# Retention: the cross term of the sample queries from rounded halves, and an earlier fetch of the samples' rows

### What is the reference?

```python
def step(s, inp):                       # per head; c = 128 for the prompt, 8 for the samples
    qc, kc, vc, lac = inp
    cum = jnp.cumsum(lac, axis=1)
    ...
    decay = jnp.exp(jnp.where(mask, diff, -jnp.inf))
    scores = jnp.einsum('bihd,bjhd->bhij', qc, kc) * decay
    intra = jnp.einsum('bhij,bjhe->bihe', scores, vc)
    cross = jnp.einsum('bihd,bhde->bihe', qc, s) * jnp.exp(cum)[..., None]
    tail = jnp.exp(cum[:, -1:, :] - cum)
    s_new = jnp.exp(cum[:, -1, :])[..., None, None] * s + jnp.einsum('bjhd,bjh,bjhe->bhde', kc, tail, vc)
    return s_new, intra + cross
```

### What was edited?

The cross term is done in float32r. The incoming state is rounded by ScalarE (`s_hi`), and VectorE takes the rest (`s_lo`); both lie in the last two blocks of the weights' high half, which are filled at the end of the phase. The rounded queries and their rest both stand in one stationary tile of 128 columns (rest in one half of the columns, rounded in the other), so that two passes, one with `s_hi` and one with `s_lo`, give all four products; the two halves of the result are added by the small matmul that puts the cross term into the output, whose right side becomes `pairs` (two stacked identities). The queries' spreading moves from GpSimd copies to one ScalarE copy and one GpSimd subtraction. The samples' q, k and v rows of head h+1 are loaded in chunk 2 of head h; their gates are loaded where all of them were before.

```diff
-        qm = sb(ctx, "r_qm", [P, NK, DB * NS], F32)
+        step = 2 * NS + NS // DB
+        qm = sb(ctx, "r_qm", [P, NK, DB * step + NS], F32R)
+        s_hi, s_lo = (spare[:, i, :].rearrange("p (k v) -> p k v", k=NK) for i in range(2))
-        crs = sb(ctx, "r_crs", [NS, RDV], F32)
+        crs = sb(ctx, "r_crs", [P, RDV], F32)
+        pairs = sb(ctx, "r_pairs", [P, NS], F32)
...
                 def load_samples(h):
-                    held(sp, q["gated"], 9 * h + B, passed)
+                    n = 9 * h - 6
+                    held(sp, q["v_ev"], n + B, passed)
+                    held(sp, q["k_ev"], n + B, passed)
+                    held(sp, q["sc_ev"], n + B, passed)
+                    held(sp, q["q_own"], h + B, passed)
                     for dst, src, m in ((qs[:, :, :], qT, NK), (kks[:, :, 0, :], kT, NK), (kks[:, :, 1, :], kT, NK),
-                                        (vvs[:, :, 0, :], vT, NV), (vvs[:, :, 1, :], vT, NV), (gs[:, :, :], gT, NV)):
+                                        (vvs[:, :, 0, :], vT, NV), (vvs[:, :, 1, :], vT, NV)):
...
+                def load_gates(h):
+                    held(sp, q["gated"], 9 * h + B, passed)
+                    rows = gT[bass.ds(h * RDV, RDV), SEQ:T]
+                    sp.dma_start(gs[:, :, :], rows.rearrange("(k p) t -> p k t", p=P)).then_inc(gates_in, 16)
...
+                        if c == 2 and more:
+                            load_samples(h + 1)
                     if more:
                         load_state(h + 1, 1, 8 * h + NCH)
-                        load_samples(h + 1)
+                        load_gates(h + 1)
...
                 def sample(h, c):
                     s = c % 2
-                    qm_cols = qm[:, :, :].rearrange("p k t -> p (k t)")
-                    pe.wait_ge(q[f"sin{s}"], 16 * (4 * h + c // 2 + 1) + B)
-                    ks = range(NK) if c < NCH - 1 else range(NK)[::-1]
-                    for k in ks:
-                        at = (k * DB + c) * NS
-                        cols = qm_cols[:, at:min(at + P, NK * DB * NS)]
-                        nc.tensor.matmul(cr_ps[0:cols.shape[1], :], cols, s_in[:, s, k, :],
-                                         start=(c == 0 and k == 0), stop=(c == NCH - 1 and k == 0))
+                    pe.wait_ge(q["s_lo"], 8 * h + c + 1 + B)
+                    for k in range(NK):
+                        for part in (s_hi, s_lo):
+                            last = nc.tensor.matmul(cr_ps[:, :], qm[:, k, c * P:(c + 1) * P], part[:, k, :],
+                                                    start=(c == 0 and k == 0 and part is s_hi),
+                                                    stop=(c == NCH - 1 and k == NK - 1 and part is s_lo))
+                    last.then_inc(q["cr_mm"], 1)
...
-                        last = nc.tensor.matmul(y_ps[:, p, 0:NS], crs[:, cols], ident[0:NS, 0:NS], start=False, stop=True)
+                        last = nc.tensor.matmul(y_ps[:, p, 0:NS], crs[:, cols], pairs[:, :], start=False, stop=True)
...
+                def state_high(h, c):
+                    act.wait_ge(q[f"sin{c % 2}"], 16 * (4 * h + c // 2 + 1) + B)
+                    act.wait_ge(q["cr_mm"], 8 * h + c + B)
+                    nc.scalar.activation(s_hi, s_in[:, c % 2, :, :], ACT.Copy).then_inc(q["s_hi"], 1)
+
+                def queries_high(h):
+                    held(act, q["ins"], 80 * (h + 1) + B, passed)
+                    held(act, q["cr_mm"], 8 * h + B, passed)
+                    nc.scalar.activation(qm[:, :, 0:DB * step].rearrange("p k (b t) -> p k b t", t=step)[:, :, :, 0:OWN],
+                                         qs[:, :, :].rearrange("p k (b t) -> p k b t", t=OWN), ACT.Copy).then_inc(q["q_hi"], 1)
...
                         if c:
+                            state_high(h, c)
                             take_sums(h, c - 1, P)
                             store_sample(h, c - 1)
...
                             samples_by_tokens(h)
+                            queries_high(h)
+                            state_high(h, 0)
...
+                def state_low(h, c):
+                    dve.wait_ge(q["s_hi"], 8 * h + c + 1 + B)
+                    nc.vector.tensor_tensor(s_lo, s_in[:, c % 2, :, :], s_hi, ALU.subtract).then_inc(q["s_lo"], 1)
...
                         if c:
                             sample_state(h, c - 1)
+                            state_low(h, c)
...
                             nc.vector.tensor_tensor(kts[NS:P, :], ktf, kts[NS:P, :],
                                                     ALU.subtract).then_inc(q["halves"], 1)
+                            state_low(h, 0)
...
-            phase_retention(nc, sb, ps, sem, A, O, ret_dram, g1_dram, ss1_dram, weights, before)
+            phase_retention(nc, sb, ps, sem, A, O, ret_dram, g1_dram, ss1_dram, weights, whi[:, KI - 2:KI, :], before)
```

More of the change, by code:

```diff
@@ L65, in shape_constants @@
     rcol[:, :, 3] = (gam ** DS)[:, None]
-    rcol[:, :NS, 4] = gam[:, None] ** (t % DS + 1)[None, :]
+    rcol[:, :, 4] = gam[:, None] ** (i % DS + 1)[None, :]
     far = -1e30
@@ L622, in _, with phase_retention @@
                 finish_last(PAIRS - 1, 1, "gate")
-def phase_retention(nc, sb, ps, sem, A, O, proj, g_dram, ss_dram, weights, stale):
+def phase_retention(nc, sb, ps, sem, A, O, proj, g_dram, ss_dram, weights, spare, stale):
     NV = RDV // P
@@ L678, in phase_retention @@
                  "gated", "ss_mm", "g_out0", "g_out1", "g_out2", "ss_out0", "ss_out1", "ss_out2",
-                 "ss_ev", "st_mm", "st_add", "sb_mm", "sb_add", "k_own", "halves", "cr_ev")
+                 "ss_ev", "st_mm", "st_add", "sb_mm", "sb_add", "k_own", "halves", "cr_ev",
+                 "q_hi", "s_hi", "s_lo", "cr_mm")
         q = {n: sem("r_" + n) for n in names}
         early, consts, passed, zeroed = sem("r_early"), sem("r_consts"), sem("r_passed"), sem("r_zeroed")
+        paired = sem("r_paired")
+        gates_in = sem("r_gates_in")
         OWN = NS // DB
@@ L782, in _ @@
                         load_samples(0)
+                        load_gates(0)
                         load_state(0, 0, 0)
@@ L891, in group @@
                         if c == 0:
-                            held(pe, q["ins"], 96 * (h + 1) + B, passed)
+                            held(pe, q["ins"], 80 * (h + 1) + B, passed)
                             turn(prep(h, NCH), n, lambda k: kks[:, k, :, :].rearrange("p a t -> p (a t)"),
@@ L914, in _ @@
                 pe.wait_ge(zeroed, 2)
+                pe.wait_ge(paired, 1)
                 group(0, first=True)
@@ L992, in group @@
                     held(act, q["sb_mm"], 8 * h + NCH + B, passed)
-                    nc.scalar.activation(crs[:, :], cr_ps[0:NS, :], ACT.Copy,
-                                         scale=rcol[0:NS, bass.ds(h, 1), 4]).then_inc(q["cr_ev"], 1)
+                    nc.scalar.activation(crs[:, :], cr_ps[:, :], ACT.Copy,
+                                         scale=rcol[:, bass.ds(h, 1), 4]).then_inc(q["cr_ev"], 1)
                     held(act, q["st_add"], 8 * h + NCH + B, passed)
@@ L1004, in _ @@
                 dma_wait(act, consts, 3)
+                act.wait_ge(zeroed, 2)
                 group(0, first=True)
@@ L1008, in _ @@
                 group(RH - 1, more=False)
+                act.wait_ge(q["cr_mm"], 8 * RH + B)
                 for k in range(KI - 2, KI):
@@ L1039, in group @@
                         if c == 0:
[L1040 to L1050, removed]
+                            held(pool, q["ins"], 80 * (h + 1) + B, passed)
+                            held(pool, q["q_hi"], h + 1 + B, passed)
+                            hi, lo = (qm[:, :, at:at + DB * step].rearrange("p k (b t) -> p k b t", t=step)[:, :, :, 0:OWN]
+                                      for at in (0, NS))
+                            nc.gpsimd.tensor_tensor(lo, qs[:, :, :].rearrange("p k (b t) -> p k b t", t=OWN), hi,
+                                                    ALU.subtract).then_inc(q["q_own"], 1)
                         add_squares(9 * h + c, P)
@@ L1055, in _ @@
                 pool.wait_ge(zeroed, 1)
-                nc.gpsimd.memset(qm[:, :, :], 0.0).then_inc(zeroed, 1)
+                nc.gpsimd.memset(qm[:, :, :].bitcast(F32), 0.0).then_inc(zeroed, 1)
                 pool.wait_ge(zeroed, 2)
@@ L1115, in group @@
                     sample_state(h, NCH - 1)
-                    dve.wait_ge(q["ins"], 96 * (h + 1) + B)
+                    dve.wait_ge(gates_in, 16 * h + 16)
                     gate(h, NCH, gs[:, :, :], NS)
                 decay_scores(prep(0, 0), 0, sc[:, 0, :], 0, P)
+                nc.vector.tensor_tensor(pairs[:, :], ident[:, 0:NS], ident[:, NS:P], ALU.add).then_inc(paired, 1)
                 dma_wait(dve, consts, 3)
```

### Where does the old version spend its time?

One profiled execution on the slowest core, in us unless ns is written; L12 is line 12 of the kernel. 1 busy time (PEld: TensorE's weight loads), 2 busy tenths in 40 slices (PEclk: granted clock), 3 DMA queues, 4 the chain that ended last, 5 costly groups with the idle time before them and its releaser, 6 DMA issues. The chain is left out here.

```text
span 2278.5 us, 42078 instructions
## 1 busy us (share of the span) xinstructions
PE 2093.8 (92%) x14126; PEld 1901.5 (83%) x14126; DVE 1270.1 (56%) x1912; ACT 857.3 (38%) x1905; POOL 385.6 (17%) x572
## 2 busy tenths in 40 slices
PE   3999999999689888999788999999999999957998
PEld 3999999999467665788588999999999999855886
DVE  7899655665234336332134767575857677663331
ACT  6212221332222224332244545454545545463331
POOL 1000000000112211000000434342434334330000
PEclk8999999999899999999989999999999999988999
DMA  4233333321778788434252233333333333265340
GB/s 146 75 97 114 109 102 100 105 100 67 221 225 245 216 239 303 139 114 127 67 135 61 74 82 84 91 80 80 89 89 85 83 90 87 67 201 152 113 125 28
DMA packets 423238, 273.94 MB, mean 120 GB/s; under 512 B 116433, under 2 KB 389041, under 8 KB 423017
## 3 DMA queue, kind: packets, MB, share of 16 engines
q1 hardware_dynamic: 374902, 242.77, 37.0%
q10 hardware_dynamic: 48144, 28.76, 4.1%
HBM read 184.59 MB, written 86.88 MB: 119 GB/s over the span
## 5 line engine op out<-in xcount | busy, mean ns | idle before, releaser
L1424 PE MATMUL p3acc_ps<-xn2hi,p3whi 128*128 128x272 f32 x1536 | 462.8, 301 | 20.5 <-DVE xn2lo L2138 14.3
L1424 PE MATMUL p3acc_ps<-xn2lo,p3whi 128*128 128x272 f32 x1536 | 447.1, 291 | 0.0
L1424 PE MATMUL p3acc_ps<-xn2hi,p3wlo 128*128 128x272 f32 x1536 | 447.0, 291 | 0.0
L246 PE MATMUL p1ps<-x1hi,w1hi 128*128 128x272 f32 x1344 | 391.0, 291 | 4.2 <-DVE y1out L527 4.2
L246 PE MATMUL p1ps<-x1hi,w1lo 128*128 128x272 f32 x1344 | 390.4, 290 | 0.0
L246 PE MATMUL p1ps<-x1lo,w1hi 128*128 128x272 f32 x1344 | 389.4, 290 | 0.0
L1424 PEld LDWEIGHTS p3acc_ps<-xn2hi,p3whi 128*128 128x128 f32 x1536 | 293.8, 191 | 21.9 <-DVE xn2lo L2138 14.5
L1424 PEld LDWEIGHTS p3acc_ps<-xn2lo,p3whi 128*128 128x128 f32 x1536 | 294.0, 191 | 0.2
L1424 PEld LDWEIGHTS p3acc_ps<-xn2hi,p3wlo 128*128 128x128 f32 x1536 | 293.4, 191 | 0.0
L246 PEld LDWEIGHTS p1ps<-x1hi,w1hi 128*128 128x128 f32 x1344 | 255.4, 190 | 4.4 <-issue 4.4
L246 PEld LDWEIGHTS p1ps<-x1hi,w1lo 128*128 128x128 f32 x1344 | 255.7, 190 | 0.0
(11 more groups left out here) (287 smaller groups left out, 4066.9 us busy)
## 6 DMA issues: line engine op xcount, KB each, us to landing
ret_proj<-y1out SPq DMA_DIRECT2D x48, 544.0 KB, 2.7
w1raw<-in_ret_w_in SPq DMA_DIRECT2D x48, 512.0 KB, 4.9
p3raw<-in_ssm_w_in SPq DMA_DIRECT2D x48, 512.0 KB, 4.3
r_vg<-ret_proj SPq DMA_DIRECT2D x64, 256.0 KB, 3.6
r_sin<-in_state_ret SPq DMA_DIRECT2D x32, 512.0 KB, 5.9
out_ret_sample<-r_sout ACTq DMA_DIRECT2D x32, 512.0 KB, 5.9
s_cr<-sums SPq DMA_DIRECT2D x64, 256.0 KB, 3.3
r_qk<-ret_proj SPq DMA_DIRECT2D x64, 128.0 KB, 2.3
```

What stands on the lines that cost most here:

```text
L246: last = nc.tensor.matmul(bank[:, 2 * at + i, 0:HB], w[s][:, idx, k, :], x[:, idx, k, i * HB:(i + 1) * HB], start=(k == 0 and j == 0), sto ...
L1424: last = nc.tensor.matmul(pr_ps[:, n % 2, 0:TB], wt[:, j % 2, k, :], x[:, k, b * TB:(b + 1) * TB], start=(k == 0 and i == 0), stop=(k == K ...
```

### How fast was the old version?

| | value |
|---|---|
| time, median of 3 runs | 2280.13 us (2279.92 to 2281.38) |
| profiled execution, its own time | 2280.4 us |
| its span | 2278.5 us |
| TensorE matmul busy | 2093.8 us, 92% |
| VectorE busy | 1270.1 us, 56% |
| ScalarE busy | 857.3 us, 38% |
| GpSimd busy | 385.6 us, 17% |
| mean granted TensorE clock | 0.961 of full |

### Faster or slower?

New time over old: 0.9982, so close to no change.

| | before | after |
|---|---|---|
| time, median of 14 runs each | 2280.55 us | 2276.26 us |
| lowest and highest | 2279.12, 2284.46 us | 2272.91, 2282.58 us |
| profiled execution / its span | 2280.4 / 2278.5 us | 2275.8 / 2274.0 us |
| TensorE matmul busy | 2093.8 us | 2082.2 us |
| VectorE, ScalarE busy | 1270.1, 857.3 us | 1311.3, 888.9 us |

The ratio after to before is 0.9982, with a 95% interval of 0.9975 to 0.9989: 4.3 us less. 22 us less were forecast.

The account below looks back on a forecast made before the run. TensorE was taken to bound retention: 26 us (matmuls), 11.7 us (fetch) and some clock, minus 6 us new waiting, gave 30 us or slightly more; less 8 to 10 for memory, 2258 us, 8 in 10 between 2243 and 2273.

Parts of the forecast that it names:

- the band of 0.2%: Whole kernel: the outcome that its time stays within 0.2% of the kernel before, given a chance of 0.06.
- Cheaper cross matmuls: Retention, each chunk's cross term: four float32r matmuls take 0.92 us where two float32 ones took 1.73; 26 us less.
- The multiplication by 32: Retention: the 0.8 us saved on one chunk's cross term was counted in each of 32 chunks, 26 us.
- Samples' rows fetched a head ahead: First chunk of heads 1 to 3: waits totalling 11.7 us vanish; some of about 2 us each lost to lower clock returns.
- The chain ahead of a head's first cross term: Once a head, copying and subtracting state 0 delays the first cross term: about 1.5 us new waiting, 6 us over four heads.
- In the other chunks ScalarE and VectorE have room: Chunks other than a head's first: ScalarE (1.15 us) and VectorE (1.3 us) fit ahead of TensorE's need; no cost added.
- A deduction of 8 to 10 us for a loop through memory: Retention chunks: at a 7.5 us period, store, new state, load and copy loop (15 us for two chunks) becomes the limit.
- 37.7 us of gain and part of 6 more: Retention: 26 us from cross matmuls, 11.7 us from earlier fetch, plus some of about 2 us lost behind each wait.

### Why was the prediction wrong?

The forecast was 2258 us (22 us less), in a range from 2243 to 2273; the measured median is 2276.3 us, 4.3 us less. The direction was right, but 0.18% is inside the band of 0.2% to which the forecast gave 0.06. The main cause of the outcome: the rounded copy of each incoming state on ScalarE and the subtraction of its rest (the state minus that copy) on VectorE cost 23.0 us (2276.3 us with them, 2253.3 us with those two operations left out and all matmuls kept; the kernel before stood at 2280.6 and 2280.1 us beside them). That takes back nearly all of the 26.8 us which the earlier fetch and the cheaper matmuls are worth together (14.5 us for the fetch alone, at 2265.6 us, and 12.3 us more for the matmuls).

Below, a head's first stretch runs from the output of its first prompt chunk to that of its second; the samples are prepared there, and the first sequence's cross term runs there. The middle is the next six chunks. Sums over such stretches are from one profiled run of each kernel.

- **Cheaper cross matmuls, 26 us forecast.** In an undisturbed chunk the step held: the period fell from 8.37 to 7.59 us, 0.78 us for a forecast of 0.81. The multiplication by 32 did not. The matmuls were worth 12.3 us at best. In the last head, which also loads the next phase's weights, the DMA engines are busy 0.94 of the time at 322 GB/s in the kernel before. Its six middle chunks took 51.7 us with the fetch alone and 52.0 us with the cheaper matmuls too (49.5 us in a kernel whose work there is the same), so 2 to 5 us of the saving ended there. From a head's last prompt chunk to the next head's first, the shorter work became 3 us longer, where 3 us less were due (37.5 us with the fetch alone, 40.6 us with the cheaper matmuls). In stretches of 4 us the granted clock falls below 0.85 at all three turns from head to head of the full change, at two of three without the states' copy and rest, at one of three in the kernel before and at none with the fetch alone. Why it falls there is open: giving the small matmul that adds the cross term to the output 64 rows instead of 128 left the time at 2253.7 us.
- **Samples' rows fetched a head ahead, 11.7 us and part of 6 forecast.** Right for the fetch by itself: 14.5 us when done alone, with the granted clock in the first stretch of heads 1 to 3 up from between 0.74 and 0.81 to 0.88. Together with the new operations it is worth only 5.8 us (2282.1 us with the rounded halves and the old fetch, 2276.3 us with both). The Trainium skill ("TensorE: Matmul & The Clock Gate", in "HAM oscillation — how this bites in real kernels") tells the same of waits for transfers: after the wait the engine runs its next work at half clock and pays a second time. The trace agrees: in the kernel before, behind the wait of 4.4 us, two 128x128 matmul records take 0.63 us together that take 0.38 us at full clock.
- **The chain ahead of a head's first cross term, 6 us forecast. This is the step that failed most, together with the next.** The wait itself was undersized, 2.2 to 2.8 us in each head instead of 1.5, 9.9 us in all. What was missed is the lower clock around it. Two shorter waits of TensorE stand ahead of it (1.45 and 1.62 us in head 1), and the granted clock falls to 0.50 behind these two in heads 1 to 3, before the third wait begins. Without the copy and the rest it is low for 3.4 us, and in two heads only; with them it is low for 6.8 us in all four, through the wait, the cross term and the four increments behind it. A first stretch takes 16.2 to 16.7 us, and 12.5 to 13.2 us without the copy and the rest. Leaving out the first sequence's copy and rest alone gave 2266.4 us, 9.8 us less, uncertain by some 4 us. VectorE's part was also longer than the 1.3 us forecast: it stood behind two other operations for 1.5 us and took 1.63 us, where alone it takes 1.22 us. The Trainium skill ("SBUF — State Buffer", in "SBUF: two separate sides") says that a VectorE operation with two inputs in SBUF and a GpSimd operation that reads SBUF hold one port pair in turn. The trace agrees: a GpSimd operation of that kind was still running for the first 0.56 us of the 1.63 us.
- **"In the other chunks ScalarE and VectorE have room", nothing forecast.** They had room, but stand in a fixed order. The other 28 copies and rests cost about 13 us (2266.4 against 2253.3 us, uncertain by some 5 us). Part of it is seen: in heads 1 and 2 the samples' rows are requested ahead of an incoming state, ScalarE waits up to 3.1 us for that state before its copy, and the sums and the store queued behind it come late; one chunk of each head then takes 8.7 us, and the six middle chunks 47.2 and 47.0 us instead of 45.5. With the halves but the old fetch, those chunks all took 7.6 us, and so they did with the new fetch but without the copy and the rest. So the two parts of the change, each harmless in these chunks, hinder each other. How the rest of the 13 us is shared out was not isolated.
- **A deduction of 8 to 10 us for a loop through memory** (store of the new state, new state, load of the next, copy; 15 us for two chunks by the forecast). Where it was placed it was wrong: all middle chunks of heads 0 to 2 took 7.58 to 7.62 us with the rounded halves and the old fetch, and 7.57 to 7.62 us without the copy and the rest, transfers landed no later (5.5 against 5.9 us), and in both TensorE's matmuls were busy all of head 0's middle. So TensorE set the period. In the last head transfers are the likely bound, by the busy share above; it was not isolated. There the second wait is only hidden behind the first: requesting the weight blocks a chunk earlier removed ScalarE's wait for them (6.3 us) and raised its wait for the incoming states from 3.7 to 8.8 us, with 2277.2 us in all.

So of 37.7 us of gain and part of 6 more in the forecast, 26.8 were there to be had, and the new operations cost 23.0 us instead of 6 and the deduction of 8 to 10. Both misses go the same way.

### What carries over to other kernels?

Work moved off a busy engine isn't paid by the receiving engine's idle share (here ScalarE was busy 38% and VectorE 56% of the kernel before, and 32 operations on each, of 1.06 and 1.27 us on average, cost 23.0 us): it costs what it delays in that engine's fixed order. Look where the chain has the least slack (here the first sequence of each head), and at what is queued behind the new operation. A wait on TensorE is to be priced with the lower clock around it, and several short waits in a row can bring it as a long one does. Time the parts of a change one by one and together: here the fetch gives 14.5 us alone, 5.8 us behind the other part, and the whole 4.3.

### What did the runs show of the hardware?

- At full clock a float32 matmul of 128x512 is two records 0.43 us apart, 0.87 us in all; a float32r matmul of the same shape follows its neighbour by 0.23 us. Two passes on halves (four matmuls) are thus 0.8 us cheaper than two float32 matmuls.
- The granted clock fell to 0.50 behind two TensorE waits of 1.16 and 1.46 us with 0.4 us of matmuls between them (the kernel without the states' copy and rest, head 1), for 3.4 us. With a third wait of 2.2 to 2.8 us after the fall or around it, it stayed low for 6.8 us. In head 1 of the kernel before it fell near the end of a single wait of 4.4 us and stayed low for 6.8 us, with a further wait of 2.0 us inside. In two heads of the kernel without the copy and the rest it did not fall, behind waits of 1.03 and 1.37 us.
- Kernels differ in how much they vary from run to run, and why is open: 2272.9 to 2282.6 us over 14 runs of the full change, 2264.4 to 2266.8 us (4 runs) with the fetch alone, 2253.0 to 2254.7 us (4 runs) without the states' copy and rest, but 2251.0 to 2257.3 us (4 runs) when the last small matmul of that kernel takes 64 rows.
